# The end of an expert stage: weights asked at the last dot, dots ahead of the token sums, sums kept in the banks, GpSimd drained ahead of half a split

**Profiler page.** How to read it: one execution, slowest core, us unless ns; L and a number is a source line. 1 busy time by engine, 2 the same in 40 slices (tenths; PEclk the granted TensorE clock), 3 DMA queues, 4 the chain that set the end, 5 groups by cost and what they waited for, 6 DMA issues and landing times. The chain is left out here.

```text
span 3522.5 us, 31148 instructions
## 1 busy us (share of the span) xinstructions
PE 2940.8 (83%) x11414; PEld 2078.7 (59%) x11414; DVE 1862.3 (53%) x2353; ACT 1140.3 (32%) x1838; POOL 2395.9 (68%) x1133
## 2 busy tenths in 40 slices
PE   5899999999977676656556765559999999999999
PEld 1687777888853333322222322228888888888887
DVE  0767465432457787868888787761137521111121
ACT  2422345444421111111121111124455344444443
POOL 0444675578936675757677667858767688888887
PEclk9999999999988887877777887769999999999999
DMA  9899743355669999999999999975445445666554
GB/s 414 309 330 354 253 156 115 131 180 191 237 258 426 425 427 425 427 425 427 415 426 427 425 427 424 427 297 206 171 150 193 141 170 192 215 203 203 192 191 167
DMA packets 305988, 1018.99 MB, mean 289 GB/s; under 512 B 21912, under 2 KB 26612, under 8 KB 234412
## 3 DMA queue, kind: packets, MB, share of 16 engines
q1 hardware_dynamic: 228864, 475.59, 38.5%
q0 software_dynamic: 73728, 536.90, 36.2%
q10 hardware_dynamic: 3244, 4.51, 0.3%
HBM read 1012.71 MB, written 4.23 MB: 289 GB/s over the span
## 5 line engine op out<-in xcount | busy, mean ns | idle before, releaser
L662 POOL TENSOR_TENSOR block_weights_lo<-weight_ring,block_weights_hi 128x1024 fp32r<-128x1024 f32 x608 | 1483.0, 2447 | 617.0 <-ACT block_weights_hi L655 516.4
L1745 PE MATMUL banks<-up_rows,pick_diagonal 128*128 128x512 f32 x1024 | 685.7, 832 | 478.4 <-DMA up_rows<-peer_up,picked_experts 422.7
L655 ACT ACTIVATE block_weights_hi<-weight_ring 128x1024 fp32r<-128x1024 f32 x608 | 641.4, 1059 | 981.8 <-PE banks L2781 314.9
L1745 PEld LDWEIGHTS banks<-up_rows,pick_diagonal 128*128 128x128 f32 x1024 | 264.5, 271 | 865.9 <-issue 780.8
L1651 POOL DMA_INDIRECT up_rows<-peer_up,picked_experts x256 | 467.7, 1827 | 337.5 <-PE banks L1745 122.9
L2024 DVE CUSTOM_DVE_ANT_0 down_rows<-down_rows,h_tokens 128x2048 f32<-128x2048 f32 x256 | 584.3, 2291 | 209.5 <-DMA down_rows<-peer_down,picked_experts 205.0
L1643 POOL DMA_INDIRECT down_rows<-peer_down,picked_experts x256 | 438.0, 1711 | 116.5 <-issue 78.1
L1980 DVE SCALAR_TENSOR_TENSOR expert_sum<-up_rows,pick_share,expert_sum 128x2048 f32<-128x2048 f32 x125 | 293.9, 2352 | 53.0 <-ACT pick_share L1857 38.3
L1851 ACT ACTIVATE pick_gelu<-pick_dots 128x2 f32<-128x2 f32 x127 | 25.8, 203 | 862.5 <-DVE pick_dots L2024 862.4
L2226 PE MATMUL banks<-block_weights_hi,h_T_hi 128*128 128x512 f32 x704 | 282.4, 401 | 5.3 <-PEq L1518 5.3
L2228 PE MATMUL banks<-block_weights_hi,h_T_lo 128*128 128x512 f32 x704 | 275.5, 391 | 0.0
(11 more groups left out here) (492 smaller groups left out, 4432.7 us busy)
## 6 DMA issues: line engine op xcount, KB each, us to landing
weight_ring<-w_in SPq DMA_DIRECT2D x232, 1024.0 KB, 4.8
cond_ring<-w_ada SPq DMA_DIRECT2D x128, 512.0 KB, 6.1
weight_ring<-w_ada SPq DMA_DIRECT2D x32, 1024.0 KB, 8.6
weight_ring<-w_out SPq DMA_DIRECT2D x32, 1024.0 KB, 4.9
weight_ring<-peer_query SPq DMA_DIRECT2D x16, 1024.0 KB, 20.9
weight_ring<-w_ret_out SPq DMA_DIRECT2D x8, 1024.0 KB, 5.0
weight_ring<-w_mlstm_out SPq DMA_DIRECT2D x8, 1024.0 KB, 4.9
weight_ring<-w_mem_kv SPq DMA_DIRECT2D x8, 1024.0 KB, 17.6
```

The costliest lines, as they stand in the source:

```text
L655: act.activation(self.hi[:, self.place(slot, h)], ring.tile[:, slot, h * self.HALF:(h + 1) * self.HALF], ACT.Copy).then_inc(self.hi_ready, 1)
L662: pool.tensor_tensor(self.lo[:, at], ring.tile[:, slot, h * self.HALF:(h + 1) * self.HALF], self.hi[:, at], ALU.subtract).then_inc(ring.us ...
L1745: mm = pe.matmul(ps[:, 4 + b], diag[:, G % 2], up[:, p % ROWS, b * CG:(b + 1) * CG], start=(G % PER_TB == 0), stop=(G % PER_TB == PER_TB - ...
```

**Starting point.**

| what | value |
|---|---|
| median of three runs | 3525.02 us (3524.16 to 3525.29) |
| the profiled execution | 3524.27 us, its span 3522.5 us |
| TensorE busy | 2940.8 us, 83% of the span |
| GpSimd busy | 2395.9 us, 68% |
| VectorE busy | 1862.3 us, 53% |
| weights of the next stage asked | 2328.43 us from the span's start |
| first token sum on VectorE | 2346.46 us |
| VectorE's last operation of the stage ends | 2367.12 us |
| first matmul of the next stage | 2371.03 us |

**Reference program.**

```python
act = gelu(einsum('thkd,td->thk', expert_down[eid], tb))          # the dots
y   = einsum('thk,thkd->td', g * act, expert_up[eid])             # the expert sum
x   = x + gt2 * y
x   = rmsnorm(x, final_g)                                         # end of the first layer
h   = rmsnorm(x, g_pre_2[0])                                      # start of the second
cols = h @ w_in_2[0]
```

**Modification.** The first weights of the next stage are asked when the last dot is done, and no longer when the last gather is issued. VectorE takes the last two dots ahead of the two full-width operations on the even sum. The product of bank and `gt2` is written back to the bank, and the second sum reads it there. The kept copy of the tokens is stored in four pieces. GpSimd drains once ahead of the split, splits only the first half of the weight tile in this stage, and the second half at the start of the next.

```diff
--- before.py
+++ after.py
@@ -654,9 +654,9 @@
             act.wait_ge(self.free, m * 2 + (h + 1))
             act.activation(self.hi[:, self.place(slot, h)], ring.tile[:, slot, h * self.HALF:(h + 1) * self.HALF], ACT.Copy).then_inc(self.hi_ready, 1)
 
-    def write_lo(self, pool, ring, piece, m):
+    def write_lo(self, pool, ring, piece, m, halves=(0, 1)):
         slot, _ = piece
-        for h in range(2):
+        for h in halves:
             at = self.place(slot, h)
             pool.wait_ge(self.hi_ready, m * 2 + (h + 1))
             pool.tensor_tensor(self.lo[:, at], ring.tile[:, slot, h * self.HALF:(h + 1) * self.HALF], self.hi[:, at],
@@ -1585,7 +1585,7 @@
         up_landed = [sem(f"up_landed{s}") for s in range(ROWS)]
         dot_done, share_ready, diag_ready = sem("dot_done"), sem("share_ready"), sem("diag_ready")
         even_added, odd_added, sum_taken = sem("even_added"), sem("odd_added"), sem("sum_taken")
-        gt2_first_in, all_asked = sem("gt2_first_in"), sem("all_rows_asked")
+        gt2_first_in = sem("gt2_first_in")
         tail_in, x2_ready, x2_squared, xf_ready, xf_squared = sem("tail_rows_in"), sem("x2_ready"), sem("x2_squared"), sem("xf_ready"), sem("xf_squared")
         x2_var, x2_root, bank_summed = sem("x2_var_ready"), sem("x2_root_ready"), sem("bank_summed")
         g_pre_in, xn_ready, xn_turned, hi_out, lo_out = sem("g_pre_in"), sem("pre_xn_ready"), sem("pre_xn_turned"), sem("pre_hi_out"), sem("pre_lo_out")
@@ -1625,11 +1625,12 @@
             sp.dma_start(final_g, io["final_g"].partition_broadcast(P)).then_inc(tail_in, 16)
             sp.wait_ge(xf_ready, 1)
             sp.dma_start(e.x_rows[:, 0], e.x[:, 0]).then_inc(e.x_kept, 16)
-            sp.wait_ge(all_asked, 1)
+            sp.wait_ge(dot_done, TB * PICKS)
             load_tiles(sp, ring, turn_of(io["w_in_2"][0], slice(SECOND_CHUNKS[0], SECOND_CHUNKS[0] + CG)), base + N + N_KV)
-            sp.wait_ge(xf_ready, 1 + FILLS_X)
-            sp.dma_start(e.x_rows[:, 1], e.x[:, 1]).then_inc(e.x_kept, 16)
-            sp.wait_ge(e.x_kept, 16 * TB)
+            for f in range(FILLS_X):
+                sp.wait_ge(xf_ready, 1 + f + 1)
+                sp.dma_start(part(e.x_rows[:, 1], f), part(e.x[:, 1], f)).then_inc(e.x_kept, 16)
+            sp.wait_ge(e.x_kept, 16 * (1 + FILLS_X))
 
         @block.gpsimd
         def _(pool):
@@ -1650,11 +1651,11 @@
                         pool.sem_inc(go, 1)
                     pool.indirect_dma_start(up[:, p % ROWS], None, io["peer_up"][0],
                                             bass.IndirectOffsetOnAxis(ap=expert[:, p:p + 1], axis=0)).then_inc(up_landed[p % ROWS], 16)
-            pool.sem_inc(all_asked, 1)
             for f in range(FILLS_X):
                 pool.wait_ge(x2_ready, 1 + f + 1)
                 pool.tensor_tensor(part(e.x[:, 1], f), part(acc[:], f), part(final_g, f), ALU.mult).then_inc(xf_ready, 1)
-            e.split2.write_lo(pool, ring, next_tile, 0)
+            pool.drain()
+            e.split2.write_lo(pool, ring, next_tile, 0, halves=(0,))
 
         @block.tensor
         def _(pe):
@@ -1995,8 +1996,8 @@
             def copy_lo(tb, f):
                 fill = tb * FILLS_X + f
                 dve.wait_ge(hi_out, fill + 1)
-                if f == 0:
-                    dve.wait_ge(e.x_kept, 16 * (tb + 1))
+                if tb or f == 0:
+                    dve.wait_ge(e.x_kept, 16 * (1 + FILLS_X) if tb else 16)
                 dve.tensor_tensor(e.hT_lo[:, tb, 4 * f:4 * f + 4], ps[:, fill % 2].rearrange("p (a t) -> p a t", a=4),
                                   e.hT_hi[:, 4 * f:4 * f + 4, tb * P:(tb + 1) * P], ALU.subtract).then_inc(lo_out, 1)
 
@@ -2015,10 +2016,6 @@
             normalize(0)
 
             for G in range(GROUPS):
-                if G == GROUPS - 1:
-                    dve.wait_ge(even_added, GROUPS - 1)
-                    step(dve.tensor_tensor(acc[:], acc[:], gt2, ALU.mult))
-                    step(dve.tensor_tensor(e.x[:, 1], e.x[:, 1], acc[:], ALU.add))
                 for p in (2 * G, 2 * G + 1):
                     dve.wait_ge(down_landed[p % ROWS], in_turn(p))
                     dve.tensor_tensor_reduce(down[:, p % ROWS], down[:, p % ROWS], h2[:, G // PER_TB], 1.0, 0.0, ALU.mult, ALU.add,
@@ -2067,10 +2064,13 @@
                     dve.wait_ge(mem_root, 1)
                     dve.reciprocal(mem_rstd[:], mem_rstd[:]).then_inc(mem_inverse, 1)
 
+            dve.wait_ge(even_added, GROUPS - 1)
+            step(dve.tensor_tensor(acc[:], acc[:], gt2, ALU.mult))
+            step(dve.tensor_tensor(e.x[:, 1], e.x[:, 1], acc[:], ALU.add))
             for f in range(FILLS_X):
                 dve.wait_ge(bank_summed, f + 1)
-                step(dve.tensor_tensor(part(acc[:], f), ps[:, 4 + f], part(gt2, f), ALU.mult))
-                dve.tensor_tensor(part(acc[:], f), part(e.x[:, 1], f), part(acc[:], f), ALU.add).then_inc(x2_ready, 1)
+                step(dve.tensor_tensor(ps[:, 4 + f], ps[:, 4 + f], part(gt2, f), ALU.mult))
+                dve.tensor_tensor(part(acc[:], f), ps[:, 4 + f], part(e.x[:, 1], f), ALU.add).then_inc(x2_ready, 1)
             dve.wait_ge(x2_squared, 1 + FILLS_X)
             step(dve.tensor_reduce(sums[:, 0, 1:2], parts[:, 0], AX, ALU.add))
             variance_x2(1)
@@ -2197,6 +2197,7 @@
 
         @block.gpsimd
         def _(pool):
+            split.write_lo(pool, ring, (0, base), 0, halves=(1,))
             pool.memset(qpad[:], 0.0).then_inc(pad_zero, 1)
             for m in range(1, SLOTS_ALL + 1):
                 split.write_lo(pool, ring, (m % SLOTS, base + m // SLOTS), m)
```

**Effect.** About level: a run takes 0.27% less time than it did.

The changed kernel takes 3514.47 us (median of nine runs, 3512.92 to 3517.66) against 3524.16 us for the kernel before in the same comparison (3522.41 to 3528.17): ratio 0.9973, 95% interval 0.9965 to 0.9982. The gain is 9.7 us where 7.2 were forecast; 3514.47 lies 0.03 us under the lower end of the range given.

A forecast was written before the change was run, and what follows sets the result against it. One chain from the last dots to the barrier ahead of the next stage was taken to set the end. Gains of 1.8 + 1.5 + 2 + 2 = 7.3 us gave 3517.8 us, range 3514.5 to 3523.0.

The forecast's parts named there:

- first token sum: End of the expert stage: with the last dots about 2 us earlier, the first token sum comes an estimated 1.8 us sooner.
- Token sums: VectorE's four pieces: with both operations reading the bank, each takes some 1.4 instead of 1.9 us, about 1.5 us in all.
- Scaled rows: VectorE's rows beside GpSimd's split: half a split, starting later, should free about 2 us.
- Barrier: Ahead of the next stage: GpSimd's drain done early frees up to 2.5 us, counted as 2 in the sum.
- the last arrival: At the barrier ahead of the next stage: GpSimd's own drain, some 7 us, was taken to arrive last.
- strongest rival forecast: GpSimd's drain costs 7 us every time; chain gains only about 2 us, ending at 3525 us; no separate chance given.

**Why the prediction was right on the direction and the sum too small.**

- **The main cause.** The end of the expert stage is one chain that no other work covers, and the next stage is busy on TensorE from its first matmul. That first matmul came at 2361.25 us in place of 2371.03, and the rest of the program kept its length (1151.47 us before, 1151.45 after), so all 9.8 us arrive. Four places gave them: an earlier first token sum, 3.4 us; token sums read from the banks, 1.7 us; scaled rows no longer beside GpSimd's split, 2.3 us; a barrier that no longer waits for GpSimd, 2.6 us (the last gather came 0.24 us later). The second half of the split, now beside the next stage's first products, cost nothing there.
- **The first token sum was the term that was mis-sized: 1.8 us were forecast, 3.4 measured.** I had the dots ending about 2 us earlier (they did, by 2.2 us) and took off a little because the last rows still had to land, but I left TensorE's clock out. Measured, the last products start 1.8 us sooner behind the last gather, which is all that was forecast; the rest is the clock. They start 0.64 us after the end of the previous group's rather than 2.45 us, with the granted clock at 1.00 rather than 0.55 of full in their first 3.5 us; the even pick's products then take 3.67 us in place of 5.37, another 1.7 us. Full is the 2.4 GHz level, half the 1.2 GHz level.
- **Neither half of that step works alone.** In the kernel before both of the last products' inputs were late: the diagonal matrix was ready 10.8 us behind the last gather, the gathered row 11.7 us. With the weights asked early again in the changed kernel, an expert row lands late, and the first token sum is 17.9 us behind the last gather; with the two full-width operations put back ahead of the last dots, the diagonal matrix comes late, and it is 17.7 us. With both as changed it is 14.5 us, before 17.9. In both half-way kernels TensorE had paused for more than 4 us and the clock was 0.58 and 0.50. The two parts alone, put on the kernel before, gave 14.9 us and brought the next stage 3.1 us nearer to the last gather (39.4 in place of 42.5).
- **Why it matters when the weights are asked.** Before, the 4 MB were asked 0.1 us ahead of the last gather and the transfers ran at 412 GB/s up to the last products; after the change they ran at 265 GB/s up to the last products, nearly idle at the end (25 GB/s in the last 1.3 us), and the rows were in. The Trainium skill, DMA: Bandwidth & Descriptors, section Issuing engines are not separate DMA queues, says that transfers started by different engines run on the same 16 DMA engines and interleave. The trace agrees: with the weights early the last dot waited 0.88 us for its rows, with the weights late 0.17 us.
- **Token sums: right, 1.7 us for 1.5.** With the intermediate product back in SBUF, the stretch from the first token sum to the reduction took 7.90 us in place of 6.21; three of four second sums took 1.26 us beside GpSimd, where those with a bank operand stayed at 0.69. (A piece is some 0.5 us shorter, as forecast, but only three of the four: the first was not slowed before either, at 0.69 us.) The Trainium skill, GPSIMD Engine Reference, section Key points, says that GpSimd shares its SBUF interfaces with VectorE and contends with operations that have two SBUF inputs. The trace agrees, with those 1.26 and 0.69 us.
- **Scaled rows: right, 2.3 us for 2.** The first two took 1.41 us in place of 3.51, the split having moved behind them (one alone takes 0.74 us, not the 0.69 that the forecast used). What moved it is the drain: without it the half split ran beside them again and VectorE's part took 9.31 us instead of 7.86, against 10.13 us before with the whole split.
- **Barrier: right on the last arrival, 2.6 us for 2, but the early drain is not all of it.** GpSimd's drain behind its gathers takes some 7 us and was the last to arrive before. With the new drain left out of the changed kernel it reappeared at the barrier (GpSimd waiting 8.31 us again), and the next stage came 2.13 us later behind the first token sum: 1.45 us of that in VectorE's scaled rows and only 0.68 us at the barrier, which lasted 1.98 us behind VectorE's end in place of 1.30. The other 1.93 us of the barrier's gain (3.91 to 1.98) were there without the new drain. The strongest rival forecast, a drain that costs its 7 us each time, fell: behind the first one, GpSimd waited 1.48 us at the barrier.
- **Half the split left to the next stage: 2.75 us, worked out from two traces.** Behind the first token sum the change gained 6.58 us (24.57 to 17.99): 1.70 by the bank sums, 2.13 by the new drain, and 2.75 that remain. The second half of the split took just that long: GpSimd's split lasted 5.12 us before and 2.37 us in the changed kernel without the new drain; it began 0.59 us behind the first scaled row in both, and the next stage came 8.33 us behind its end in both. Of the 2.75 us, 0.82 show in VectorE's scaled rows (10.13 to 9.31) and 1.93 at the barrier. This leaves nothing for the store in four pieces. No run undid the half split or the store by itself.

**What to carry to other kernels.**

At the end of a stage, look at everything that the last operation waits for (here a gathered row and the diagonal matrix): bringing only one of two late arrivals forward can give nothing, and an arrival a little too late can cost as much again through TensorE's clock. Ask for bulk loads of the next stage behind the last small transfers that the chain waits for, as long as they still land in time. A drain on GpSimd behind its gathers was best placed here where the work that it holds back would have slowed VectorE; hidden in GpSimd's idle time right behind the gathers, it left the stage 1.45 us longer.

**What was not expected of the hardware.**

- A drain on GpSimd behind its gathers takes about 7.0 us although the gathered rows had landed well before: the gap ahead of the half split is 7.37 us, it begins at 2350.02, and the last products had run from 2342.13 us on. With one made already, GpSimd's wait at the barrier, drain and all, was 1.48 us.
- In the changed kernel and the four others with its early start, TensorE paused 0.64 to 1.99 us ahead of the last group, and the even pick's products took 3.67 us. In the three with a late start it paused 2.45, 4.04 and 4.61 us, and they took 5.37 or 5.38 us, at a clock of 0.50 to 0.58 in the first 3.4 us. The length of the pause is not the whole of it: in the run that paused for 4.61 us, the group before had come after a pause of 3.94 us and ran at full clock (3.67 us). Why one pause is followed by a fall and another is not stays open here.
- A drain that is late in the right place acts as a delay: moved to right behind the gathers, where it costs nothing, it let the half split run beside VectorE, and the stage became 1.45 us longer.
